# Two narrow experts in one pass, interleaved with a wide expert

## The diff under test

An entry of `PASSES` is now a wide expert, or two narrow experts that share one pass: one expert on each strip of 64 columns. A shared pass has 14 units, each with 6 tiles: 3 of either expert. The last narrow expert (rank 7) has a pass of its own with both strips, as before. The units of a wide pass and a shared pass alternate: ranks 0 and (3, 4), then ranks 1 and (5, 6). The loop now serves rank 2, and rank 7 comes last. Gathers for later passes and returns of finished ones are cut into pieces, and one piece is done between two units (`between`). The passes have more buffers of their own for this (four gathered inputs, two output rows, two pairs of PSUM banks), which lie partly where tiles lay that are no longer needed.

```diff
-BEFORE, LOOPED, AFTER = [0, 3, 4], 1, [5, 6, 2, 7]
+PASSES, LOOPED = [(0,), (3, 4), (1,), (5, 6), (7, 7)], 2
+BEFORE, AFTER = [[0, 1], [2, 3]], [[4]]
...
-        hN, ysb = cut(2, D), cut(D)
-        xg, selT = [cut(KC * P) for _ in range(2)], [cut(TOK) for _ in range(2)]
-        sel, selg = cut(2, P), cut(2, P)
+        hN, xg, selT = cut(2, D), [cut(KC, P) for _ in range(4)], [cut(TOK) for _ in range(4)]
+        sel, selg = [cut(2, P) for _ in range(2)], [cut(2, P) for _ in range(2)]
...
+        XG, YSB, YBANK = [0, 1, 2, 3, 1], [0, 1, 0, 1, 1], [4, 6, 4, 6, 4]
...
-        def pass_units(r):
-
-            return EXPERT_UNITS * CAP[r] // P
-
-        def unit_tiles(r, i, k):
-
-            wide_tiles = 1 if CAP[r] == P else 2
-            return [(r, wide_tiles * i + h, k) for h in range(wide_tiles)]
-
-        def tile_order(ranks):
-
-            units = [(r, i) for r in ranks for i in range(pass_units(r))]
+        def is_wide(q):
+
+            return len(PASSES[q]) == 1
+
+        def pass_units(q):
+
+            return EXPERT_UNITS if len(set(PASSES[q])) == len(PASSES[q]) else EXPERT_UNITS // 2
+
+        def unit_tiles(q, i, k):
+
+            if len(set(PASSES[q])) == len(PASSES[q]):
+                return [(r, i, k) for r in PASSES[q]]
+            return [(r, i + h * EXPERT_UNITS // 2, k) for h, r in enumerate(PASSES[q])]
+
+        def tile_order(units):
+
             out = unit_tiles(*units[0], 0) + unit_tiles(*units[0], 1)
             for n, u in enumerate(units):
                 if n + 1 < len(units):
...
                 out += unit_tiles(*u, 2)
             return out
 
-        TILES = tile_order(BEFORE) + tile_order(AFTER)
-        LOOP_TILES = tile_order([LOOPED])
-        N_BEFORE, N_LOOP = len(tile_order(BEFORE)), len(LOOP_TILES)
+        def group_units(g):
+
+            return [(q, i) for i in range(pass_units(g[0])) for q in g]
+
+        UNITS_BEFORE = [u for g in BEFORE for u in group_units(g)]
+        UNITS_AFTER = [u for g in AFTER for u in group_units(g)]
+        UNITS = UNITS_BEFORE + UNITS_AFTER
...
+                def prepare_part(q, part, out):
+
+                    if part == 0:
+                        pe.wait_ge(sem("moe_sel"), q + 1)
+                    if part < 2:
+                        last = gather_half(sel[q % 2 if q < 4 else 1], part, out)
                     else:
+                        last = turn_selection(selg[q % 2 if q < 4 else 1], out)
+                    last.then_inc(sem("moe_prepared"), 1)
...
+                def two_strips(out, x, tiles, done):
+
                     for c in range(KC):
-                        for h in range(2):
-                            last = mm(bank[par][64 * h:64 * h + 64, cols], x[:, 64 * c:64 * c + 64],
-                                      m8(slots[h])[:, c, :], start=(c == 0), stop=(c == KC - 1))
+                        for g in range(2):
+                            last = mm(out[64 * g:64 * g + 64], x[:, c, 64 * g:64 * g + 64], m8(tiles[g])[:, c, :],
+                                      start=(c == 0), stop=(c == KC - 1))
                             if c == KC - 1:
-                                last.then_inc(used_sem(r, k), 1)
+                                last.then_inc(done, 1)
...
+                def down_narrow(first_bank, par, tiles, first, final, done):
+
+                    for c in range(2):
+                        for h in range(2):
+                            for g in range(2):
+                                last = mm(bank[first_bank + h][64 * g:64 * g + 64, :],
+                                          mhidT[par][:, P * c + 64 * g:P * c + 64 * g + 64],
+                                          m2(tiles[g])[:, c, 512 * h:512 * h + 512],
+                                          start=(first and c == 0), stop=(final and c == 1), skip_group_check=True)
+                                if c == 1 and h == 1:
+                                    last.then_inc(done, 1)
...
+                def between(g, n):
+
+                    if g == 0 and 16 <= n < 22:
+                        q, part = 2 + (n - 16) // 3, (n - 16) % 3
+                        pe.wait_ge(sem("moe_taken"), 3 * q + part)
+                        prepare_part(q, part, 3)
+                    if g == 1 and 1 <= n < 9:
+                        q, b = (n - 1) // 4, (n - 1) % 4
+                        if (q, b) == (0, 0):
+                            pe.wait_ge(sem("moe_taken"), 12)
                         else:
...
+                            pe.wait_ge(sem("moe_added"), added[(q, b)] - 1)
+                        back(q, b, 3)
+                    if g == 1 and 16 <= n < 19:
+                        if n == 16:
+                            pe.wait_ge(sem("moe_added"), added[(1, 3)])
+                        pe.wait_ge(sem("moe_taken"), n - 4)
+                        prepare_part(4, n - 16, 3)
+
+                def run(groups, units):
+
                     gate(*units[0])
-                    up(*units[0])
-                    for n, (r, i) in enumerate(units):
-                        u = unit_at[(r, i)]
-                        ahead = units[n + 1] if n + 1 < len(units) else None
-                        if ahead:
-                            gate(*ahead)
-                            if ahead[1] == 1 and r != ranks[0]:
-                                bring_back(ranks[ranks.index(r) - 1])
+                    gate_or_up(*units[0], 1)
+                    for m, (q, i) in enumerate(units):
+                        u = unit_at[(q, i)]
+                        if m + 1 < len(units):
+                            gate(*units[m + 1])
+                        if groups is BEFORE:
+                            between(m // 28, m % 28)
                         pe.wait_ge(sem("moe_hid"), u + 1)
+                        if u == 0:
+                            pe.wait_ge(sem("moe_taken"), 6)
                         turn_hidden(u % 2).then_inc(sem("moe_turned"), 1)
-                        if ahead and ahead[1] == pass_units(r) - 1 and r != ranks[-1]:
-                            prepare(ranks[ranks.index(r) + 1])
-                        if ahead:
-                            up(*ahead)
-                        pe.wait_ge(sem("moe_hidT"), u + 1)
-                        down_rows(r, i, u % 2)
-                    bring_back(ranks[-1])
+                        if m + 1 < len(units):
+                            gate_or_up(*units[m + 1], 1)
+                        down(q, i)
...
+                for q in range(2):
+                    for part in range(3):
+                        prepare_part(q, part, [[6, 7, 3], [4, 5, 2]][q][part])
+                run(BEFORE, UNITS_BEFORE)
+                pe.wait_ge(sem("moe_taken"), 15)
+                for q in (2, 3):
+                    for b in range(4):
+                        if (q, b) > (2, 1):
+                            pe.wait_ge(sem("moe_added"), added[(q, b)] - 2)
+                        back(q, b, [3, 4][b % 2])
+                pe.wait_ge(sem("moe_added"), added[(3, 3)])
                 with pe.Fori(0, over_passes(pe)) as j:
                     looped_pass(j)
-                group(AFTER)
+                run(AFTER, UNITS_AFTER)
+                for b in range(4):
+                    if b == 3:
+                        pe.wait_ge(sem("moe_added"), added[(4, 0)])
+                    back(4, b, [3, 6, 7, 3][b])
...
+                def take_pass(q):
+                    wait_used(dve, q, pass_units(q) - 1, 2)
+                    take_y(ysb[YSB[q]], YBANK[q]).then_inc(sem("moe_added"), 1)
+
+                def add_part(q, b, src):
+                    dve.wait_ge(sem("moe_back"), 4 * q + b + 1)
                     two = accT[:, 2 * b:2 * b + 2, :]
-                    ps = bk([3, 6, 7, 3][b], 2, TOK)
-                    return v.tensor_copy(two, ps) if r == BEFORE[0] else add(two, two, ps)
-
...
+                    last = v.tensor_copy(two, bk(src, 2, TOK)) if q == 0 else add(two, two, bk(src, 2, TOK))
+                    last.then_inc(sem("moe_added"), 1)
+
+                def between(g, n):
+                    if g == 0 and n in (2, 3):
+                        select_pass(n)
+                    if g == 0 and n == 27:
+                        take_pass(0)
+                    if g == 1 and n == 0:
+                        take_pass(1)
+                    if g == 1 and 1 <= n < 9:
+                        add_part((n - 1) // 4, (n - 1) % 4, 3)
+                    if g == 1 and n == 10:
+                        select_pass(4)
+                    if g == 1 and n == 27:
+                        take_pass(2)
...
+                for m in range(len(UNITS_BEFORE)):
+                    hidden(m)
+                    between(m // 28, m % 28)
+                take_pass(3)
+                for q in (2, 3):
+                    for b in range(4):
+                        add_part(q, b, [3, 4][b % 2])
                 with dve.Fori(0, over_passes(dve)) as j:
```

(248 more changed lines are left out.)

125 lines of the change are left out of this document (57 added, 68 removed).

## The computation

```python
logits = (xt @ P['moe_router'][i]).astype(F32)
top_v, top_i = lax.top_k(logits, TOP_K)          # TOP_K = 2
w = jax.nn.softmax(top_v, axis=-1)
gates = jnp.sum(w[..., None] * jax.nn.one_hot(top_i, N_EXPERTS), axis=1)
for e in range(N_EXPERTS):                        # N_EXPERTS = 8, D_FF_EXPERT = 3584
    y = (jax.nn.silu(xt @ P['moe_w_gate'][i, e]) * (xt @ P['moe_w_up'][i, e])) @ P['moe_w_down'][i, e]
    out = out + gates[:, e:e + 1] * y
```

## Baseline

| | before |
|---|---|
| median of 3 runs | 2145.61 us (2143.92 to 2149.93) |
| profiled execution, its own time | 2149.0 us |
| span of that execution | 2147.2 us |
| TensorE matmuls, busy | 2003.8 us (93%) |
| VectorE / ScalarE, busy | 492.4 / 229.8 us |
| granted TensorE clock, mean | 0.978 |
| HBM read | 507.68 MB, 237 GB/s over the span |
| expert weight loads | 336 of 1024 KB, all issued by the sync engine |

### One profiled run, no edit

The page is one execution under the profiler, slowest core; times in us unless marked ns, Lnnn a source line. Parts: engine busy times, 40 slices in busy tenths (PEclk is TensorE's granted clock), DMA queues, the critical chain, the costliest instruction groups (busy, mean ns, idle before and its releaser), DMA issues.

```text
span 2147.2 us, 25817 instructions
## 1 busy us (share of the span) xinstructions
PE 2003.8 (93%) x11164; PEld 1503.7 (70%) x11164; DVE 492.4 (23%) x1035; ACT 229.8 (11%) x486; POOL 11.6 (1%) x24
## 2 busy tenths in 40 slices
PE   6999899999999989989997999997999998899997
PEld 3876668887888868878886776554677555477754
DVE  1244444123000144455334001110100101010012
ACT  0120002101000023110202000000000000000001
POOL 0000000000000000000000000000000000000000
PEclk8999999999999999999998999999999999999999
DMA  9435463323333443200221997999998699999794
GB/s 387 168 113 222 161 232 121 136 98 120 154 150 144 145 150 101 95 16 28 98 80 54 423 367 289 408 421 421 421 347 297 251 421 421 421 421 350 278 393 195
DMA packets 73568, 510.99 MB, mean 238 GB/s; under 512 B 9202, under 2 KB 10674, under 8 KB 11892
## 3 DMA queue, kind: packets, MB, share of 16 engines
q1 hardware_dynamic: 72820, 508.76, 60.7%
q0 software_dynamic: 640, 0.66, 0.1%
HBM read 507.68 MB, written 1.70 MB: 237 GB/s over the span
## 4 chain that ended last, share of the span: by engine, by line
PE 50%; DMA 6%; SPq 4%; DVE 2%; issue 1%; ACT 1%; DVEq 0%; ACTq 0%
PE bank L550 22%; PE bank L1027 10%; PE bank L1004 7%; DMA area<-in_moe 6%; SPq L468 4%; PE bank L867 3%; PE bank L750 1%; PE bank L748 1%; PE bank L890 1%; PE bank L1011 1%; PE bank L740 1%; DVE area L1379 1%; PE bank L1041 1%; PE bank L1038 1%; PE bank L719 0%
## 5 line engine op out<-in xcount | busy, mean ns | idle before, releaser
L550 PE MATMUL bank<-hT,area 128*128 128x256 f32 (+1 forms) x2080 | 462.6, 383 | 8.8 <-DVE hT L1382 8.8
L550 PEld LDWEIGHTS bank<-hT,area 128*128 128x128 f32 (+1 forms) x2080 | 393.9, 191 | 72.9 <-issue 11.5
L550 PE MATMUL bank<-area,mixer 128*128 128x256 f32 (+1 forms) x1408 | 309.7, 375 | 2.0 <-ACT mixer L1300 2.0
L1004 PE MATMUL bank<-area,mixer 128*64 128x256 f32 x2240 | 267.3, 393 | 37.3 <-DMA area<-in_moe 36.9
L550 PEld LDWEIGHTS bank<-area,mixer 128*128 128x128 f32 (+1 forms) x1408 | 256.3, 188 | 52.5 <-issue 20.8
L1027 PE MATMUL bank<-area,mixer 128*64 128x512 f32 (+1 forms) x896 | 277.9, 593 | 1.4 <-ACT mixer L1326 0.9
L1004 PEld LDWEIGHTS bank<-area,mixer 128*64 128x64 f32 x2240 | 170.7, 141 | 135.3 <-issue 69.9
L1377 DVE TENSOR_TENSOR mixer<-mixer,bank 128x256 f32<-128x256 f32 (+1 forms) x156 | 66.2, 424 | 786.1 <-ACT mixer L1317 646.6
L1027 PEld LDWEIGHTS bank<-area,mixer 128*64 128x64 f32 (+1 forms) x896 | 104.9, 157 | 128.9 <-issue 116.4
L563 PE MATMUL bank<-area,cS 128*32 128x256 f32 x768 | 93.9, 405 | 17.8 <-DMA area<-in_ada 17.8
L1379 DVE TENSOR_TENSOR area<-area,bank 128x512 f32<-128x512 f32 x106 | 68.2, 684 | 108.6 <-PE bank L750 82.7
(11 more groups left out here) (286 smaller groups left out, 1376.0 us busy)
## 6 DMA issues: line engine op xcount, KB each, us to landing
area<-in_moe SPq DMA_DIRECT2D x336, 1024.0 KB, 17.5
area<-in_mix SPq DMA_DIRECT2D x62, 1024.0 KB, 4.9
area<-in_ada SPq DMA_DIRECT2D x48, 1024.0 KB, 6.9
area<-in_dense SPq DMA_DIRECT2D x33, 1024.0 KB, 6.9
cst<-in_cst SPq DMA_DIRECT2D x1, 2125.5 KB, 12.1
xT<-in_xT SPq DMA_DIRECT2D x1, 1024.0 KB, 21.2
out_yT<-xT SPq DMA_DIRECT2D x4, 256.0 KB, 2.5
mixer<-in_wbB SPq DMA_DIRECT2D x2, 256.0 KB
```

The lines of the kernel that those rows point to most:

```text
L550: last = mm(out, a, b, start=(n == 0), stop=(n == len(pairs) - 1), **kw)
L1004: last = mm(bank[par][64 * h:64 * h + 64, cols], x[:, 64 * c:64 * c + 64], m8(slots[h])[:, c, :], start=(c == 0), stop=(c == KC - 1))
```

## A guess before measuring

It took loads to set the two mixed groups' end, nearly tied with TensorE: 1172 + 628 = 1800, plus 15, 159 (loop), 82 (rank 7) and 27 gives 2083; 8 for stalls makes about 2090 us, range 2070 to 2113.

## Measured

Run time went down by 2.3%.

The changed kernel takes 2097.01 us (median of 4 runs, 2096.23 to 2099.08), the kernel before 2147.45 us (4 runs). The ratio is 0.9772, with a 95% interval of 0.9757 to 0.9788: 50 us faster, inside the forecast range of 2070 to 2113.

A forecast was written before the change was run, and what follows sets the result against it.

The forecast's parts named there:

- mixing them makes a tie: One wide and two narrow experts together: 314 us of loads against 306 of TensorE plus about 8, both always at work.
- the 306: TensorE time for the units of one wide and two narrow experts: 150 + 156 us.
- The 8: About 8 us of TensorE for gathers and returns, added to the units of one wide and two narrow experts.
- Stalls in groups without slack, 8 us: Allowance of 8 us added to the sum for stalls in groups with no slack, giving about 2090 us.
- 1815 + 8 = 1823 in my sum: End of the two groups: loads end at 1800, 15 us for last down and returns, 8 us for stalls.
- 1800: Predicted end of the two groups' loads: start at 1172 plus 628 us of loads.
- 15: Time after the two groups' loads for the last down and the returns of two passes standing alone, 15 us.
- Gathers and returns fall from 8 to 5, worth some 10 us: Fewer passes need fewer gathers and returns; a wide gather is 6.2 us with a cold start; worth some 10 us.
- The loop, 159 us: The loop with its gather and return, after the two groups, was to take 159 us.
- the last narrow expert (rank 7) with the end, 82 + 27 = 109 us: Rank 7 from a full ring, 82 us, then the last return and layer norm as now, 27 us.
- The way to the slower side: Each of 28 interleaved units stalls 3 us awaiting two experts' tiles: 84 us more, about 2165 us; slower given 0.05.

## Looking back

### Why the prediction was right

The main cause of the gain is the alternation of wide units (one expert on all 128 columns of TensorE) and strip units (two experts that share a pass, 64 columns each). With it alone undone (all wide units of a group, then all strip units), the kernel took 2139.3 us against 2097.0, so 42 of the 50 us came back. It works by keeping the transfers at 421 GB/s: without it they fall to 366 and 358 GB/s in the two wide passes, 43 us of lost transfer time, and TensorE then waits for tiles for 46 us in these groups, against 3.6 us with it.

Runs of both unit orders and of the kernel before, each with all and with half of the expert bytes (only the first 14 tiles whole), split the gain:

| | full loads | half loads | cost of loads |
|---|---|---|---|
| before | 2144.7 | 2098.5 | 46 |
| shared passes, one after the other | 2139.3 | 2079.2 | 60 |
| shared passes, alternating (the change) | 2097.0 | 2088.5 | 8.5 |

(The changed kernel at full loads was timed in another session, where the kernel before took 2147.5 us; differences across the two sessions are uncertain by some 3 us.) So the change saves some 38 us of load cost. The other 10 us are TensorE work: 19 saved, less 9 for alternating.

- **The sets of three experts are bound by TensorE and loads in turn, and mixing them makes a tie. Right.** I put 314 us of loads against 314 of TensorE (306 for the units, 8 for gathers and returns) for each group. Measured, the two groups take 643.2 us, with TensorE busy 636.8 us and the transfers at 421 GB/s all through. With half loads they take 639.0 us (1184.90 to 1823.94), so TensorE alone needs 319.5 us for a group. Of these the units take 304.9 (14 pairs of 21.77 us) and the rest 14.6. So the 306 held because it had been rounded up for records missing from the trace: the same units apart take 299.9, and the sum had no price for alternating. The 8 was too small. The tie leans to TensorE, where I said that the loads set the end.
- **Stalls in groups without slack, 8 us. About right in size, mostly for another reason.** The two groups came to an end at 1825.65, against 1815 + 8 = 1823 in my sum. Waits for tiles in them were 3.6 us. The loads came within 4 us: by the bytes moved, the last of the 252 tiles of these groups arrived at about 1804, where I had 1800. TensorE finished 21 us behind that tile and not 15. I put these 6 us down to its under-counted gathers and returns and to the alternating; no run separates them.
- **Gathers and returns fall from 8 to 5, worth some 10 us. The net of 10 us was luck; both parts were off.** They fall from 8 to 6: the loop has one too. At half loads the form with shared passes one after the other is 19.3 us faster than the old order, which is the price of all that the sharing and the placing of pieces save. The rows of gathers, returns and turned selections, with the idle time before them, account for 14.5 of it (76.3 us against 61.8); where the other 5 lie, and what the placing alone is worth, was not separated. Alternating then costs 9.3 us, for which the sum had no term.
- **The loop, 159 us, and the last narrow expert (rank 7) with the end, 82 + 27 = 109 us. Right:** 160.6, and 109.3 us (1986.26 to the end at 2095.6). Here 4.5 us of waits for tiles are left, more than in the mixed groups.
- **The way to the slower side, 3 us of stall at each of the 28 strip units. It did not happen:** 6 waits, the longest 0.9 us. A pair of units needs 9 tiles, 9 x 1.05 MB / 421 GB/s = 22.4 us, against 21.77 us of TensorE. Where the loads set the pace, a pair took 22.37 us (1293.66 to 1316.03) and each strip unit waited only the difference.

On that pair in the changed kernel, the row that carries the wait is the "up" of the strip unit:

```profile
1293.66 3.62 PE L583 MATMUL bank<-area,mixer 128*128 128x256 f32 x16
...
1305.22 3.67 PE L1033 MATMUL bank<-area,mixer 128*64 128x256 f32 x32 [0.54 <-DMA area<-in_moe]
...
1316.03 3.62 PE L583 MATMUL bank<-area,mixer 128*128 128x256 f32 x16
```

The rate of 421 GB/s was the price on which everything hung, and it held for 643 us. The Trainium skill, page "DMA: Bandwidth & Descriptors", section "Where 436 GB/s comes from", gives about 358 GB/s as the limit of HBM for a core, a stack's 716 GB/s divided by two cores, and 435 GB/s as the ceiling of the fabric; it says that for transfers from HBM the 358 binds. In this case, with one core running, it does not: 421 GB/s is near the ceiling. By 358 the loads of the two groups would be an estimated 738 us.

### What to carry to other kernels

When stages lean on different limits, a ring of slots for weight tiles evens them out only over its own depth (here 14 tiles, or 35 us of loads, against passes of 150 us). Alternate the units of a load-hungry stage and a load-light one, and count both sides for the pair (here 22.4 us of loads against 21.8 us of TensorE) before expecting more from either. Running the same work with half the bytes is a cheap way to split a gain into "loads" and "work" when only the time is looked at. And count the passes in the program: a loop is a pass too.

### What I had not expected of the hardware

Going from full-width matmuls to 64-column strips and back costs TensorE time: about 0.1 us at a boundary between their long accumulations, 0.35 us for a pair of units with the "down" behind each switch, 9 us over 28 pairs. The Trainium skill says in "TensorEngine Tiling (Array Packing)", section "Key Properties", that a change of the tiling mode drains TensorE. These rows agree with it, though they show only the lost time and not the drain itself.

Long waits also cost clock. In the kernel before, the same 32 strip matmuls took 3.67 us after most waits, but 5.36 us after a wait of 2.85 us. The timeline rows, and the windows of this stretch and the next:

```profile
1502.28 5.36 PE L1004 MATMUL bank<-area,mixer 128*64 128x256 f32 x32 [2.85 <-DMA area<-in_moe]
1507.57 0.44 PE L1011 MATMUL bank<-cst,mixer 128*128 128x128 f32 x2
1507.93 3.67 PE L1004 MATMUL bank<-area,mixer 128*64 128x256 f32 x32
```

```profile
1503.00:1508.00 5.00, 5.00 (x33) 3.32 (x31) 0.00 (x0) 0.00 (x0) 0.00 (x0) 0.69 1.01 415
1508.00:1515.00 7.00, 7.00 (x50) 3.34 (x49) 0.84 (x2) 0.77 (x2) 0.00 (x0) 1.00 1.02 424
```

The granted clock of that stretch was 0.69, a mix of 2.4 and 1.2 GHz, and then 1.00 again. It is not every such wait: after another of 2.83 us (1456.17) the 32 matmuls took 3.67 us. Of the 8 waits of these rows of 2.75 to 3.71 us, 6 were followed by 4.98 to 5.36 us; none of the 11 shorter ones was. The six cost 9.5 us, which with 36.9 us of waits makes the 46 us that loads cost the kernel before. With the alternation undone, TensorE waited longer in all, but no single wait for tiles exceeded 1.9 us, and the granted clock was 1.00 in every one of the four stretches of its groups.
